# One joined opening stage for tokens and memory keys and values, and reordered vector work in the level scores and the memory attention

## What was changed

- `load_tokens` and both `memory_keys_values` become one block, `start`. The raw memory rows are turned at once, and the division by their root mean square moves from before the product to the copy that takes a result out of its bank. All 16 chunks of both layers run in one loop; turning the tokens, the biases and the keys stands between chunks. The weight loads are issued ahead of the small parameter loads, and the first chunks of the next projection are loaded before the block ends.
- In `score_levels` the difference is taken in two halves with fixed sign, so the absolute value on ScalarE is gone. There are three factor buffers instead of two, and the mask of a level comes before the difference of a later level. The memory attention is spread over 8.2 levels instead of 9.
- In the memory attention of both layers ScalarE copies the turned probabilities of the unit before ahead of the exponentials of this one, and VectorE scales a unit's probabilities after it has taken out the unit before.

```diff
-def load_tokens(nc, g, a):
+def start(nc, g, a, next_chunks):
...
+    chunks = KT // WTILES
+    TOTAL = 4 * chunks
+    X_STEPS, X_TILES = KT // 2, 2
...
+        scaled_high, scaled_low = (sb(f"memkv_scaled_{n}", [P, KT, MEM_LEN], F32R) for n in ("high", "low"))
+        weights_high, weights_low = (sb(f"memkv_weights_{n}", [P, 2, WTILES, WCOLS], F32R) for n in ("high", "low"))
+        both = sb("memkv_keys_squares", [P, 2, QT, MEM_WIDTH])
+        keys, squares = both[:, 0], both[:, 1]
...
+        turned_columns = g.h[:, :, 0:MEM_LEN]
+        banks = ctx.enter_context(nc.psum_tensor("start_banks", [P, 8, 512], F32))
...
+        VEC_JOB, MEM_JOB, PE_JOB, BIAS_JOB = 0, 1, 1 + chunks, 2 + chunks
+        X_JOB = {0: 3 + chunks, 1: 4 + chunks, 2: 5 + chunks}
+        KEY_JOB = [6 + chunks, 13 + chunks]
+        for n in range(3, X_STEPS):
+            X_JOB[n] = 8 + chunks + n - 3
+        X_AFTER = {4: (0, 1), 6: (2,), 11: (3, 4), 12: (5, 6), 13: (7,)}
+        LEAVE_AT = {6: 0, 9: 1, 13: 2}
...
+        def pair(job):
+            return banks[:, 4 + 2 * (job % 2):6 + 2 * (job % 2)]
+        def source(q):
+            layer, part, c = q // (2 * chunks), q // chunks % 2, q % chunks
+            return chunks_of(a.w_mem_kv[layer])(part, c)
...
+        def acc(s, t):
+            return banks[:, 2 * (s % 2) + t, :]
...
         @block.sync
         def _(sp):
+            def load(q):
+                if q >= RING:
+                    sp.wait_ge(g.weights_used, q - RING + 1)
+                sp.dma_start(g.ring[:, q % RING], source(q)).then_inc(g.weights_loaded[q % RING], 16)
             for ap, name in params:
                 names = "abc"[:len(ap.shape)]
                 flat = ap.rearrange(f"{' '.join(names)} -> ({' '.join(names)})").rearrange("(r p) -> r p", p=P)
-                sp.dma_start(vec_rows[VEC[name]:VEC[name] + flat.shape[0]], flat).then_inc(params_loaded, 16)
+                sp.dma_start(vec_rows[VEC[name]:VEC[name] + flat.shape[0]], flat).then_inc(vec_loaded, 16)
+            for q in range(RING):
+                load(q)
             sp.dma_start(pe_rows[:], a.nsa_cmp_pe[0].rearrange("k l d -> (k l) d")).then_inc(params_loaded, 16)
             sp.dma_start(table[0:BUCKETS], a.rel_bias).then_inc(params_loaded, 16)
             sp.dma_start(onehot[:], a.bucket_onehot).then_inc(params_loaded, 16)
             sp.dma_start(g.gate_bias[:], a.nsa_gate_b.rearrange("a n -> n a")).then_inc(params_loaded, 16)
             sp.dma_start(g.pages[:], a.page_table.rearrange("b n -> (b n)").unsqueeze(0)).then_inc(params_loaded, 16)
-            load_first_chunks(sp, g, chunks_of(a.w_mem_kv[0]), 0)
-            sp.wait_ge(copied, 3)
-            sp.dma_start(g.bias_dram, bias[:]).then_inc(bias_stored, 16)
+            for q in range(RING, TOTAL):
+                load(q)
+                if q == 9:
+                    sp.wait_ge(pair_taken[BIAS_JOB % 2], BIAS_JOB // 2 + 1)
+                    sp.dma_start(g.bias_dram, bias[:]).then_inc(bias_stored, 16)
+                if q == 11:
+                    sp.wait_ge(copied, QT)
+                    for t in range(QT):
+                        sp.dma_start(out(0, 0, t), keys[:, t]).then_inc(keys_stored, 16)
+                if q == 14:
+                    sp.wait_ge(copied, 2 * QT)
+                    for t in range(QT):
+                        sp.dma_start(out(0, 1, t), g.mem_v[0][:, t]).then_inc(stored, 16)
+            load_first_chunks(sp, g, next_chunks, TOTAL)
+            sp.wait_ge(copied, 3 * QT)
+            for t in range(QT):
+                sp.dma_start(out(1, 0, t), keys[:, t]).then_inc(stored, 16)
+            sp.wait_ge(copied, 4 * QT)
+            for t in range(QT):
+                sp.dma_start(out(1, 1, t), g.mem_v[1][:, t]).then_inc(stored, 16)
             sp.wait_ge(bias_stored, 16)
...
-        def _(act):
-            for t in range(QT):
-                act.dma_start(memory[:, t], a.mem_prompt[0, t * P:(t + 1) * P]).then_inc(memory_loaded, 16)
-            for t in range(QT):
-                act.dma_start(rows[:, t], a.x_prompt[0, t * P:(t + 1) * P]).then_inc(tokens_loaded, 16)
-            act.dma_start(sampled[:], a.x_sample.rearrange("b l d -> (b l) d")).then_inc(tokens_loaded, 16)
...
-            for t in range(QT):
-                nc.scalar.activation(scratch[:], memory[:, t], ACT.Square,
-                                     accum_out=ss[:, t:t + 1]).then_inc(mem_squared, 1)
-                act.wait_ge(mem_squared, t + 1)
-            act.wait_ge(mem_mean, 1)
-            nc.scalar.activation(ss[:], ss[:], ACT.Sqrt).then_inc(mem_root, 1)
-            for s in range(KT // 4):
-                act.wait_ge(turned, 3 + KT // 4 + s + 1)
-                nc.scalar.activation(g.mem[:, 4 * s:4 * s + 4], banks[:, 4 * (s % 2):4 * (s % 2) + 4, 0:MEM_LEN],
-                                     ACT.Copy).then_inc(mem_copied, 1)
+            sp.wait_ge(params_loaded, 16 * 5)
+            sp.wait_ge(keys_stored, 16 * QT)
+            sp.wait_ge(stored, 16 * 3 * QT)
...
         @block.tensor
         def _(pe):
-            pe.wait_ge(consts, 2)
-            pe.wait_ge(params_loaded, 16 * (len(params) + 5))
-            nc.tensor.transpose(banks[:, 0, 0:VECS], vec_rows[:], g.ident[0:VECS, 0:VECS]).then_inc(turned, 1)
-            nc.tensor.transpose(banks[:, 1, 0:2 * CMP_LEN], pe_rows[:],
-                                g.ident[0:2 * CMP_LEN, 0:2 * CMP_LEN]).then_inc(turned, 1)
-            pe.wait_ge(row_ones, 1)
-            nc.tensor.matmul(banks[0:HEADS, 2, :], table[:], onehot[:], start=True, stop=True).then_inc(turned, 1)
-            pe.wait_ge(tokens_loaded, 16 * (QT + 1))
-            pe.wait_ge(copied, 3)
-            for s in range(KT // 4):
...
+            def free_pair(job):
+                wait(pe, pair_taken[job % 2], job // 2)
+            def turn_memory(n):
+                free_pair(MEM_JOB + n)
+                to = pair(MEM_JOB + n).rearrange("p b (k m) -> p (b k) m", k=2)
+                for o in range(WTILES):
+                    kt = n * WTILES + o
+                    for t in range(QT):
+                        mm = nc.tensor.transpose(to[:, o, t * P:(t + 1) * P], memory[:, t, kt * P:(kt + 1) * P], g.ident[:])
+                mm.then_inc(turned, 1)
+            def turn_tokens(n):
+                pe.wait_ge(tokens_loaded, 16 * (QT + 1))
+                free_pair(X_JOB[n])
+                for o in range(X_TILES):
+                    cols = slice((n * X_TILES + o) * P, (n * X_TILES + o + 1) * P)
+                    for t in range(QT):
+                        nc.tensor.transpose(pair(X_JOB[n])[:, o, t * P:(t + 1) * P], rows[:, t, cols], g.ident[:])
+                    mm = nc.tensor.transpose(pair(X_JOB[n])[:, o, SEQ:TOKENS], sampled[:, cols],
                                              g.ident[0:SAMPLED, 0:SAMPLED])
                 mm.then_inc(turned, 1)
-            pe.wait_ge(mem_scaled, QT)
-            for s in range(KT // 4):
-                if s < 2:
-                    pe.wait_ge(copied, 3 + KT // 4 + s - 1)
-                else:
-                    pe.wait_ge(mem_copied, s - 1)
-                for o in range(4):
-                    t = 4 * s + o
-                    for q in range(QT):
-                        mm = nc.tensor.transpose(banks[:, 4 * (s % 2) + o, q * P:(q + 1) * P],
-                                                 memory[:, q, t * P:(t + 1) * P], g.ident[:])
-                mm.then_inc(turned, 1)
+            def turn_keys(layer):
+                pe.wait_ge(keys_scaled, layer + 1)
+                for half in range(2):
+                    free_pair(KEY_JOB[layer] + half)
+                    to = pair(KEY_JOB[layer] + half)
+                    for e in range(2):
+                        h = 2 * half + e
+                        for t in range(QT):
+                            mm = nc.tensor.transpose(to[:, e, t * P:(t + 1) * P], squares[:, t, h * HD:(h + 1) * HD],
+                                                     g.ident[:])
+                    mm.then_inc(turned, 1)
+            pe.wait_ge(consts, 2)
+            pe.wait_ge(vec_loaded, 16 * len(params))
+            nc.tensor.transpose(pair(VEC_JOB)[:, 0, 0:VECS], vec_rows[:], g.ident[0:VECS, 0:VECS]).then_inc(turned, 1)
+            pe.wait_ge(memory_loaded, 16 * QT)
+            turn_memory(0)
+            turn_memory(1)
+            for q in range(TOTAL):
+                s, c = divmod(q, chunks)
+                if s >= 2 and c == 0:
+                    pe.wait_ge(copied, QT * (s - 1))
+                pe.wait_ge(split, q + 1)
+                for k in range(WTILES):
+                    kt = c * WTILES + k
+                    for t in range(QT):
+                        high, low = (x[:, kt, t * P:(t + 1) * P] for x in (scaled_high, scaled_low))
+                        nc.tensor.matmul(acc(s, t), high, weights_high[:, c % 2, k], start=(kt == 0), stop=False)
```

(265 more changed lines are left out.)

99 lines of the change are left out of this document (12 added, 87 removed).

## What the kernel has to compute

```python
hp = rms_norm(yp, g_mix[i])
mkv_p = (rms_norm(mem_prompt, g_mem[i]) @ w_mem_kv[i]).reshape(bp, MEM_LEN, 2, MEM_HEADS, HEAD_DIM)
...
def mem_attention(qm, mem_kv, g_q, g_k):
    q = rms_norm(qm, g_q)
    k = rms_norm(mem_kv[:, :, 0], g_k)
    v = mem_kv[:, :, 1]
    s = jnp.einsum('blhd,bmhd->bhlm', q, k).astype(jnp.float32) * HEAD_DIM ** -0.5
    p = jax.nn.softmax(s, axis=-1)
    return jnp.einsum('bhlm,bmhd->blhd', p.astype(v.dtype), v).reshape(b, l, MEM_WIDTH)
...
def nsa_compress(rows, pe, w1, b1, w2):
    blk = rows[:, :nc * L_CMP].reshape(b, nc, L_CMP, g, d) + pe[:, None, :]
    flat = jnp.moveaxis(blk, 3, 2).reshape(b, nc, g, L_CMP * d)
    return jax.nn.silu(flat @ w1 + b1) @ w2
...
def step(s, inp):                       # gated linear attention, one chunk
    qc, kc, vc, ac = inp
    bc = jnp.cumsum(ac, axis=2)
    o_inter = jnp.einsum('bhcd,bhde->bhce', qc * jnp.exp(bc), s)
    diff = bc[:, :, :, None, :] - bc[:, :, None, :, :]
    decay = jnp.exp(jnp.where(tril[:, :, None], diff, -jnp.inf))
    att = jnp.einsum('bhid,bhjd,bhijd->bhij', qc, kc, decay)
    o_intra = jnp.einsum('bhij,bhje->bhie', att, vc)
```

## Where the time went without the edit

| what | value |
|---|---|
| measured, median of 3 (lowest, highest) | 3523.07 us (3521.96, 3527.87) |
| the profiled execution, its span | 3520.66 us, 3518.8 us |
| TensorE busy, whole span | 3194.0 us (91%) |
| VectorE, ScalarE, GpSimd busy | 45%, 37%, 6% |
| TensorE's mean granted clock | 0.948 of full speed |
| the first three blocks | 0 to about 161 us |
| `compress` with layer 0's memory attention | about 325 to 680 us |
| `score_levels` with layer 1's memory attention | about 2331 to 2462 us |

### Profiler output for the unedited kernel

The page is one execution under the profiler, slowest core; times in us unless marked ns, Lnnn a source line. Parts: engine busy times, 40 slices in busy tenths (PEclk is TensorE's granted clock), DMA queues, the critical chain, the costliest instruction groups (busy, mean ns, idle before and its releaser), DMA issues. The chain is left out here.

```text
span 3518.8 us, 56593 instructions
## 1 busy us (share of the span) xinstructions
PE 3194.0 (91%) x23855; PEld 2984.5 (85%) x23855; DVE 1583.9 (45%) x1660; ACT 1285.2 (37%) x1320; POOL 201.2 (6%) x137
## 2 busy tenths in 40 slices
PE   7799999975678999999999999956789999999999
PEld 5699999843347999999999999944289999999999
DVE  4543444336554544434443354344654443344433
ACT  3432345324563443333332342245134333233322
POOL 0000001002430000000000000023300000000000
PEclk9899999968888999999999999967789999999999
DMA  4545444333654455555555545301644555555553
GB/s 154 177 157 190 138 153 139 112 115 101 211 168 141 147 161 162 167 168 168 162 163 167 169 145 166 119 32 62 225 170 144 164 162 164 168 168 164 162 165 135
DMA packets 317268, 537.10 MB, mean 153 GB/s; under 512 B 18245, under 2 KB 115519, under 8 KB 316104
## 3 DMA queue, kind: packets, MB, share of 16 engines
q1 hardware_dynamic: 316440, 529.73, 46.3%
q10 hardware_dynamic: 624, 4.46, 0.3%
HBM read 517.23 MB, written 25.19 MB: 154 GB/s over the span
## 5 line engine op out<-in xcount | busy, mean ns | idle before, releaser
L509 DVE TENSOR_TENSOR project_weights_low<-ring,project_weights_high 128x2048 fp32r<-128x2048 f32 x344 | 788.4, 2292 | 1207.0 <-ACT project_weights_high L441 1207.0
L441 ACT ACTIVATE project_weights_high<-ring 128x2048 fp32r<-128x2048 f32 x344 | 658.7, 1915 | 1256.9 <-PE project_banks L369 1256.7
L367 PE MATMUL project_banks<-high,project_weights_high 128*128 128x288 f32 x2560 | 761.9, 298 | 31.1 <-DVE project_weights_low L499 27.3
L368 PE MATMUL project_banks<-low,project_weights_high 128*128 128x288 f32 x2560 | 760.1, 297 | 0.0
L369 PE MATMUL project_banks<-high,project_weights_low 128*128 128x288 f32 x2560 | 759.9, 297 | 0.0
L367 PE MATMUL project_banks<-up_high,project_weights_high 128*128 128x288 f32 x2048 | 605.4, 296 | 0.0
L368 PE MATMUL project_banks<-up_low,project_weights_high 128*128 128x288 f32 x2048 | 605.2, 296 | 0.0
L369 PE MATMUL project_banks<-up_high,project_weights_low 128*128 128x288 f32 x2048 | 605.1, 295 | 0.0
L367 PEld LDWEIGHTS project_banks<-high,project_weights_high 128*128 128x128 f32 x2560 | 486.9, 190 | 32.8 <-DVE project_weights_low L499 28.0
L368 PEld LDWEIGHTS project_banks<-low,project_weights_high 128*128 128x128 f32 x2560 | 486.6, 190 | 0.0
L369 PEld LDWEIGHTS project_banks<-high,project_weights_low 128*128 128x128 f32 x2560 | 485.3, 190 | 0.0
(11 more groups left out here) (510 smaller groups left out, 3032.4 us busy)
## 6 DMA issues: line engine op xcount, KB each, us to landing
ring<-in_w_up_dram SPq DMA_DIRECT2D x128, 1024.0 KB, 5.2
ring<-in_w_down_dram SPq DMA_DIRECT2D x128, 1024.0 KB, 5.1
ring<-in_gla_w_in_dram SPq DMA_DIRECT2D x40, 1024.0 KB, 5.0
h<-in_cache_nsa_kv_dram SPq DMA_DIRECT2D x256, 128.0 KB, 2.3
ring<-in_w_out_dram SPq DMA_DIRECT2D x32, 1024.0 KB, 5.2
ring<-in_nsa_w_in_dram SPq DMA_DIRECT2D x28, 1024.0 KB, 5.1
sp_keys_values<-in_cache_nsa_kv_dram SPq DMA_DIRECT2D x80, 256.0 KB, 3.8
ring<-in_w_mem_kv_dram SPq DMA_DIRECT2D x16, 1024.0 KB, 6.3
```

Source lines behind the costliest of these rows:

```text
L367: nc.tensor.matmul(bank, w_high, moving_high[:, kt], start=(kt == 0), stop=False)
L368: nc.tensor.matmul(bank, w_high, moving_low[:, kt], start=False, stop=False)
L441: nc.scalar.activation(weights_high[:, c % 2], g.ring[:, c % RING], ACT.Copy).then_inc(rounded, 1)
L509: nc.vector.tensor_tensor(weights_low[:, c % 2], g.ring[:, c % RING], weights_high[:, c % 2].bitcast(F32), ALU.subtract).then_inc(split, 1)
```

## On the chip

New time over old: 0.9869, so faster.

| | before | after |
|---|---|---|
| median (lowest to highest) | 3522.52 us (3519.16 to 3527.87) | 3476.84 us (3475.76 to 3480.36) |
| span of the profiled execution | 3518.8 us | 3474.7 us |
| mean granted clock | 0.948 | 0.950 |

The ratio is 0.9869 with a 95% interval of 0.9857 to 0.9881. (Each median is of four runs; the 3523.07 us of before was that of the first three.)

The account below looks back on a forecast made before the run. The prediction took TensorE's waits, not its work, to bound the opening, and VectorE's wait for GpSimd to matter in the level scores. Terms 22 + 8 + 1 = 31 us faster gave 3492 us, range 3480 to 3504 us.

Parts of the forecast that it names:

- The opening, forecast 22 us: Before the first projection: TensorE's waits shrink from 46.4 to 26.5 us, 20 us less, plus 2 us from fewer low-clock restarts.
- 26.5 us for what is left: Opening: TensorE waits expected to remain of 46.4 us, made of 8.5, 7, 4 and 7 us.
- 8.5 us for the first data: Start of the opening: TensorE still waits 8.5 us until the memory rows have landed, as before.
- 7 us for the first copy, rounding and low part: Opening: TensorE wait expected to remain for the first copy, rounding and low part, 7 us by estimate.
- 4 us for chunks 2 and 3 of the first layer: Opening: 4 us wait, as memory tiles are turned one chunk ahead of a chain longer than a chunk's product.
- 7 us at the end of the block: End of the opening: 7 us wait, next weights already loaded but the last store still holding the block open.
- 2 us for fewer restarts at the lower clock: Opening: 2 us gained beyond the shorter waits, from fewer restarts at the lower clock.
- The level scores, forecast 8 us: Level scores: third buffer mostly turns VectorE's wait into a longer instruction; mask, reductions and missing absolute value gain 8 us.
- 1 us per level: Level scores: estimated gain in each of eight levels from mask and reductions running meanwhile and the missing absolute value.
- The compression, forecast 1 us: Compression: TensorE is full there, so the new order gains only 1 us.
- The strongest way to the other side: VectorE copies and GpSimd multiplies stall 16 chunks and 9 levels 2 us each: 50 us back, 3542 us; slower 0.01.

## Review

### Why the prediction had the direction right and the size wrong

**The main cause.** The joined opening is the largest part. With it alone the kernel was 27.1 us faster than before (ratio 0.9923, interval 0.9906 to 0.9939), and in the traces of before and after the first projection starts 24.6 us earlier. TensorE's waits make up 19.0 us of that; the largest is at the border between the two layers, where 12.4 us became 1.6 us. Which of the opening's reorderings gives how much was not run apart; it is read from the traces. The second part is the stage of the level scores, 138.2 us before and 119.2 us after: the later place of the difference and the third buffer, which free VectorE from waiting for GpSimd, and the absolute value that left ScalarE.

**The opening, forecast 22 us, measured 24.6 us: right in its mechanism, partly by luck in its size.** The argument was that the change takes no product away and shortens what TensorE waits. Its waits fell from 47.5 to 28.5 us, and the forecast had 26.5 us for what is left. Term by term it was less exact, and misses to both sides cancelled:
- 8.5 us for the first data: 9.3 us.
- 7 us for the first copy, rounding and low part: 5.5 us.
- 4 us for chunks 2 and 3 of the first layer, which wait for the turned memory: 1.2 us. Another 1.6 us, which no term had, stood before the first product of the second layer.
- 7 us at the end of the block: 10.9 us. The prediction saw that a last store would hold the block open, but not what now stands ahead of it in its queue. The engine that issues the transfers waited 1.8 us for the last stores before the change and 6.2 us after it. After it the last of four prefetched weight chunks, 1 MB, is issued at 125.1 us, and only then the key stores, 125.5 us, whose keys had been ready since about 100 us, and the value stores, 126.5 us. That this costs the 4 us is read from the trace; no run left the prefetch out or stored the keys earlier.
- 2 us for fewer restarts at the lower clock: about 1 us. Products ran 0.43 us apart instead of 0.23 us for 15 products in two places before, and for 10 in one place after. A larger term was missing: turning the tokens, counted as work of constant length, took 13.7 us alone in a row and about 8.5 us between products.

The rows of the end of the block, the first of before, the second of after (waits of the DMA-issuing engine):

```profile
SPq L212 <- DMA out_mem_kv_prompt_dram<-mem_v: 1.8, 1, 1.8
```

```profile
SPq L655 <- DMA out_mem_kv_prompt_dram<-mem_v: 6.2, 1, 6.2
```

**The level scores, forecast 8 us, measured 19.0 us: this is the step that failed.** The prediction read from two rows that VectorE and GpSimd do not run such operations together, and concluded that the wait of 3.6 us per difference would turn into a longer instruction, so that about 1 us per level would be gained.
- The reading of the rows was right. With three buffers and the difference placed ahead of the mask, as before the change, a half difference of 0.94 us took 4.21 us beside a GpSimd multiply of 4.01 us, and VectorE was busy for 86.4 us of the stage instead of 68.9 us with two buffers in the same order.
- The conclusion was too small because the order was taken for a detail. The difference now comes after the mask and after steps of the memory attention, and GpSimd's multiply of the keys has mostly ended when it starts. Putting back only that order made the stage 5.9 us longer; putting back only the two buffers 1.6 us, which is within the noise of one stage time (138.2 and 139.9 us for the same code); both together 13.4 us (119.2 to 132.6 us). Starting from the old order on two buffers, the new order alone gives 11.8 us and the third buffer alone 7.5 us. The prediction had 8 us for all that the change does in this stage.
- The absolute value was counted within that 1 us per level. Alone in the kernel before, its removal shortened the stage by 7.2 us (kernel ratio 0.9978, interval 0.9969 to 0.9987); put back alone into the changed kernel it made the stage 10.3 us longer (whole kernel 9.3 us, with intervals that overlap). ScalarE is idle for half of the stage, yet this instruction, 1.5 to 1.6 us in each of eight levels, moved the stage by 7.2 to 10.3 us for the 11.5 us of ScalarE's time. The likely reason is that it stands in an order in which the engines wait for each other; no run shows that apart.
- The memory attention's own order and its spread over fewer levels are worth 3.1 us by the stage with them put back, little above the noise of a stage time.

These do not add up: 13.4 us for order and buffer together, 10.3 us and 3.1 us make 26.8 us, not 19.0 us. On one path, from the changed kernel to the one with two buffers and the old order of mask and difference, 13.4 us are lost; the rest, the absolute value and the memory attention's order together, is 5.6 us to the kernel before (138.2 us) or 7.3 us to the one with the opening alone (139.9 us, the same stage code). The parts overlap.

Of the 14.7 us by which the kernel beat the forecast, 11.0 us lie in this stage and 2.6 us in the opening. The compression gave 1 us less than forecast, and the remaining 2 us lie in no stage that the change touches; their cause is open.

The Trainium skill, page "SBUF — State Buffer", section "Who interferes with whom", says that a VectorE instruction with two SBUF inputs contends with a GpSimd instruction that reads SBUF, and that the one that comes later is blocked for the other's whole length. The trace agrees for the difference and GpSimd's multiply: 4.21 us against 0.94 us, ending 0.8 us after the multiply.

**The compression, forecast 1 us: nothing measured.** The time from its first to its last product is 332.9 us before, 333.0 us after, and 333.0 us with the old memory attention order. TensorE is at 9 tenths in that stretch of the page of before, as the prediction argued.

**The strongest way to the other side** was a stall at each chunk and each level, 50 us. In the opening the four waits for the low part sum to 8.3 us, of which 5.5 us is the first, so the joined loop did not stall; and the level stage became 19.0 us shorter, so neither did the levels.

### What to carry to other kernels

Where programs are merged in a fixed order on four engines, shares of busy time do not tell what an instruction is worth: an engine idle for half of a stage can still set its length, and what an instruction costs there is best bounded by its whole duration times its count (here 11.5 us for a measured 7.2 to 10.3 us), not by a guess of a small part. When a change removes a wait by a buffer and also moves other work into the time of that wait, cost the two together and from the order on the engine, since they overlap: here 11.8 us and 7.5 us alone, 13.4 us together. And when the next stage's loads are moved ahead, look at which stores stand behind them in the same queue at the border.

### What was not expected of the hardware

TensorE ran the same transposes at two paces, and the granted clock did not show it. In the kernel before, it turned the memory in one row of equal instructions, right behind the tokens. Two windows of it, one microsecond each:

```profile
35.00:36.00 1.00, 1.00 (x6) 1.00 (x5) 0.00 (x0) 0.56 (x1) 0.00 (x0) 1.00 0.00 0
36.00:37.00 1.00, 1.00 (x10) 0.98 (x9) 0.00 (x0) 0.69 (x2) 0.00 (x0) 1.00 0.00 0
```

Five transposes in a microsecond became nearly ten, about 0.2 and 0.1 us each, while the clock column reads 1.00 in both and the engine had been idle until 16.3 us and fully busy since 19.7 us. The first 16 transposes of the changed kernel took 3.42 us, about 0.2 us each, and later groups of eight 0.79 us, 0.1 us each. Where the column does change, the pace follows it: the first products of the changed kernel ran 0.43 us apart at a granted clock of 0.50, the lower level of 1.2 GHz, and 0.23 us apart at full clock, 2.4 GHz:

```profile
18.40:20.00 1.60, 1.57 (x4) 1.28 (x5) 1.27 (x4) 1.60 (x2) 0.00 (x0) 0.50 0.97 392
```

The same factor of about two makes it likely that the early transposes ran at the lower level as well, and that the token turning of before paid for that; no run here settles it. The Trainium skill, page "TensorE: Matmul & The Clock Gate", section "Seeing it yourself", warns that the recorded clock events have been observed to be unreliable. That fits these rows and would explain the 1.00.
